# Layer 1 attention: the order of division and maximum on VectorE, and of exponential and output copy on ScalarE

**Profile.** The page is one execution under the profiler, slowest core; times in us unless marked ns, Lnnn a source line. Parts: engine busy times, 40 slices in busy tenths (PEclk is TensorE's granted clock), DMA queues, the critical chain, the costliest instruction groups (busy, mean ns, idle before and its releaser), DMA issues.

```text
span 4320.3 us, 57224 instructions
## 1 busy us (share of the span) xinstructions
PE 4138.9 (96%) x19812; PEld 3477.3 (80%) x19812; DVE 2763.8 (64%) x5000; ACT 1221.0 (28%) x1744; POOL 2234.4 (52%) x1784
## 2 busy tenths in 40 slices
PE   6898999999999899999988889999999999999998
PEld 6778987888888688888786679878888888888886
DVE  7675199999225787777633431899993116666665
ACT  2232012223322233332233421122222223333332
POOL 2322436787778654444341124457777776444440
PEclk8988999999999999999998989999999999999999
DMA  5652123333345898888532511233333338888883
GB/s 213 236 192 95 67 108 122 127 127 127 127 141 190 319 333 313 313 316 314 191 127 93 190 49 64 105 111 127 127 125 126 127 127 320 301 291 290 290 287 128
DMA packets 336632, 796.69 MB, mean 184 GB/s; under 512 B 71409, under 2 KB 73169, under 8 KB 335986
## 3 DMA queue, kind: packets, MB, share of 16 engines
q1 hardware_dynamic: 175248, 500.38, 32.5%
q10 hardware_dynamic: 83426, 159.68, 10.0%
q0 software_dynamic: 77824, 134.97, 9.4%
HBM read 640.41 MB, written 154.42 MB: 184 GB/s over the span
## 4 chain that ended last, share of the span: by engine, by line
PE 68%; POOL 14%; DVE 10%; issue 5%; ACT 1%; DMA 1%; SPq 0%; ACTq 0%; DVEq 0%; POOLq 0%
POOL gate_d L569 14%; PE acc L600 9%; PE acc L602 8%; PE acc L601 8%; PE aux L863 5%; PE aux L864 5%; PE aux L865 5%; PE acc L865 5%; PE acc L863 5%; PE acc L864 5%; PE acc L820 1%; PE acc L818 1%; PE acc L819 1%; PE aux L670 1%; PE aux L788 1%
## 5 line engine op out<-in xcount | busy, mean ns | idle before, releaser
L569 POOL DMA_INDIRECT gate_d<-gate_v,spot_i x1024 | 1161.2, 1134 | 430.9 <-issue 348.9
L600 PE MATMUL acc<-a_hi,w_hi 128*128 128x512 f32 (+1 forms) x3248 | 1187.2, 366 | 54.1 <-DVE a_lo L1408 32.4
L601 PE MATMUL acc<-a_lo,w_hi 128*128 128x512 f32 (+1 forms) x3248 | 1172.8, 361 | 0.0
L602 PE MATMUL acc<-a_hi,w_lo 128*128 128x512 f32 (+1 forms) x3248 | 1172.6, 361 | 0.0
L600 PEld LDWEIGHTS acc<-a_hi,w_hi 128*128 128x128 f32 x3248 | 615.2, 189 | 151.4 <-issue 51.4
L601 PEld LDWEIGHTS acc<-a_lo,w_hi 128*128 128x128 f32 x3248 | 615.1, 189 | 81.3 <-issue 0.5
L602 PEld LDWEIGHTS acc<-a_hi,w_lo 128*128 128x128 f32 x3248 | 614.6, 189 | 80.0
L1611 DVE TENSOR_TENSOR w_lo<-w_in,w_hi 128x1024 fp32r<-128x1024 f32 x224 | 273.7, 1229 | 463.7 <-ACT w_hi L1190 459.3
L536 POOL DMA_INDIRECT found<-in_v,where_i x256 | 324.0, 1265 | 456.7 <-DVE total L1796 402.4
L517 POOL CAST w_hi<-w_in 128x1024 fp32r<-128x1024 f32 (+1 forms) x89 | 95.9, 1078 | 728.1 <-DMA w_in<-in_wq 252.6
L1775 DVE TENSOR_TENSOR w_lo<-w_in,w_hi 128x1024 fp32r<-128x1024 f32 x256 | 313.0, 1224 | 232.1 <-ACT w_hi L1229 231.6
(11 more groups left out here) (257 smaller groups left out, 5995.0 us busy)
## 6 DMA issues: line engine op xcount, KB each, us to landing
w_in<-in_u SPq DMA_DIRECT2D x256, 512.0 KB, 4.2
w_in<-in_v SPq DMA_DIRECT2D x256, 512.0 KB, 4.4
gate_d<-zeros ACTq DMA_DIRECT2D x32, 2048.0 KB, 8.5
act_s<-l_out ACTq DMA_DIRECT2D x256, 256.0 KB, 2.0
ag<-act_s SPq DMA_DIRECT2D x256, 256.0 KB, 5.0
ag<-gate_d SPq DMA_DIRECT2D x256, 256.0 KB, 6.0
w_in<-in_in SPq DMA_DIRECT2D x32, 512.0 KB, 6.2
w_in<-in_wq SPq DMA_DIRECT2D x32, 512.0 KB, 3.4
```

Of the source, the lines that this page charges most:

```text
L569: pool.indirect_dma_start(gate_d[l], bass.IndirectOffsetOnAxis(ap=spot_i[:, n, k:k + 1], axis=0), gate_v[:, n, k:k + 1], None).then_inc(sp ...
L600: pe.matmul(out, wh, hi[:, k, n], start=(k == 0), stop=False)
L601: pe.matmul(out, wh, lo[:, k, n], start=False, stop=False)
L602: return pe.matmul(out, wl, hi[:, k, n], start=False, stop=(k == kt - 1))
```

**Timings so far.**

- time, median of three: 4313.72 us
- the profiled execution: its time, its span: 4322.15 us, 4320.3 us
- PE, DVE, ACT, POOL busy: 96%, 64%, 28%, 52% of the span
- the 40 units' divisions: 2333.5 to 2499.6 us
- 2380 to 2410 us: PE busy, granted clock: 27.70 of 30 us, 1.00
- 2410 to 2440 us: PE busy, granted clock: 25.04 of 30 us, 1.00
- 2470 to 2500 us: PE busy, granted clock: 24.34 of 30 us, 0.83
- ScalarE's read of the exponentials' sum, which follows them: 0.19 us
- rotation's first product, VectorE (L1426) x8 in layer 1: 0.68 us

**Computes.**

```python
def attend_blocked(q, k, v, scale, sink=None):
    ...
    def block(qblk):
        s = jnp.einsum('bqhgd,bkhd->bhgqk', qblk, k).astype(jnp.float32) * scale
        ...
            p = jax.nn.softmax(s, axis=-1)
        return jnp.einsum('bhgqk,bkhd->bqhgd', p.astype(v.dtype), v)
```

**Change tried.** On VectorE the division of a unit moves ahead of the maximum of the following one: maximum of v, division of v, maximum of v + 1, where it was maximum of v, maximum of v + 1, division of v. The rotation moves with the division of b = 1. On ScalarE the exponentials of unit v + 2 now stand ahead of the output copy of unit v.

```diff
@@ ScalarE
                     act.wait_ge(pt_done, NUNIT + v + 1)
                     act.activation(pt1[:, 0:n], flat1[:, 0:n], ACT.Copy).then_inc(pt_ready, 1)
-                    act.wait_ge(pv_done, NUNIT + v + 1)
-                    act.activation(y[rows, h // 2, b * P:(b + 1) * P], flat1[rows, 768:896], ACT.Copy)\
-                       .then_inc(pv_read, 1)
                 if u < NUNIT:
-                    h, b = divmod(u, NT)
-                    n, st = (P if b == 0 else T), stat[:, u % 2, :]
+                    n, st = (P if u % NT == 0 else T), stat[:, u % 2, :]
                     act.wait_ge(neg_ready, NUNIT + u + 1)
                     if u >= 2:
                         act.wait_ge(pt_done, NUNIT + u - 1)
                     act.activation(p_sb[:, u % 2, 0:n], flat0[u % 2][:, 0:n], ACT.Exp, bias=st[:, 1:2],
                                    scale=SCALE_C, accum_out=st[:, 2:3]).then_inc(s_read, 1)
+                if u >= 2:
+                    act.wait_ge(pv_done, NUNIT + v + 1)
+                    act.activation(y[rows, h // 2, b * P:(b + 1) * P], flat1[rows, 768:896], ACT.Copy)\
+                       .then_inc(pv_read, 1)
@@ VectorE
             turn_head(0)
-            for u in range(NUNIT + 2):
-                if u >= 2:
-                    v = u - 2
+            for u in range(NUNIT + 1):
+                if u >= 1:
+                    v = u - 1
```

**After the run.** The edit cost 1.1% of the run time.

The changed kernel took 4369.48 us (median of four runs, 4357.72 to 4373.12) beside 4317.85 us for the kernel before (four runs, 4313.51 to 4322.48): a ratio of 1.0112, with a 95% interval from 1.0095 to 1.0128. By that ratio it is slower by about 48 us (the medians are 51.6 us apart), and above the upper end of the predicted range, 4366 us.

What follows compares the result with a forecast made beforehand. The prediction took TensorE to bound the stage, with gaps before most transposes. Its terms, 29 + 6.5 − 6, gave about +30 us (some 0.7%), hence 4344 us, range 4330 to 4366.

Steps and rivals of the forecast that it cites:

- the rotation's delay: At b = 1 the rotation, ahead of the next maximum, waits for the permutation; transposes 4.1 us later, seven times, 29 us.
- shorter wait: Transposes wait for the output's copy behind the exponential: 0.6 us at b = 3 of heads 0-6, four in last; 6.5 us.
- time given back where GpSimd had slowed a division: Division of b = 4 now falls ahead of GpSimd's subtraction; about 1 us in six heads, about 6 us returned.
- A lower clock of TensorE: Could add to the loss as new gaps bring other stretches near the one at 0.83; no size given.
- the way to a faster kernel: Rotation's delay hidden under TensorE's key product, earlier divisions saving 0.6 us in some 15 units: near 4305 us; faster 0.04.

**Why the prediction was wrong in its size, and right in its direction.**

The prediction was 4344 us, about 30 us slower, from a range of 4330 to 4366; the kernel took 4369.48, slower by about 48 us in the trace, 42.1 of them in the stage that the change touches. The forecast's sum had three terms: the rotation's delay, a shorter wait in other units, and time given back where GpSimd had slowed a division. A lower clock of TensorE was named beside it, without a price.

**The main cause** is that VectorE's rotation of the next head's queries moved ahead of the next unit's maximum. There it waits for TensorE's permutation, and so holds back that maximum, the exponential that needs it, and whatever ScalarE has queued behind the exponential. In the whole change that is the output's copy, without which TensorE may not start the next transposes: TensorE waited 45.7 us for it in the stage, 2.3 before. With the rotation alone moved behind the maximum, the stage fell from 208.2 to 173.9 us (166.1 before the change), and the kernel took 1.0034 times as long as before instead of 1.0112.

**The rotation's delay, 4.1 us seven times, 29 us: right.** The interval between the transposes of b = 0 and b = 1 grew from 3.12 to 7.12 us in each of seven heads, 28.0 us.

**The step that failed: the clock stood in the text as something that "could add" and in the sum as nothing.** It was the second largest term. TensorE idled for 4.31 to 4.46 us in each of seven heads; the granted clock went from 1.00 to 0.50 (2.4 to 1.2 GHz) during the idle time and stayed there for the first 3.5 us of work, in every one of the seven. The units behind the gap took 7.14 us where they took 5.22 before, 13.4 us in all. With the gap filled by products that nobody reads, the transposes at the gap's end came just as late, and this term vanished: the units behind took 5.19 us, and 13.7 us less in the stage.

The trace of the kernel before held a price for it, inside the stretch of 30 us whose clock of 0.83 the prediction quotes. In the last head TensorE's gap for the division was 1.40 us, and behind it the clock stood at 0.50 for 8 us and five transposes, 0.76 us at full clock, took 1.33 us (the second line: stretch, its length, busy us and instructions of PE, PEld, DVE, ACT and POOL, granted clock, DMA share, GB/s):

```profile
2487.12 1.33 PE L1006 MATMUL aux<-ident,p_sb 128*128 128x128 f32 x5 [1.40 <-DVE p_sb L1911]
2488.00:2496.00 8.00, 7.55 (x24) 5.05 (x23) 1.60 (x4) 2.57 (x5) 0.00 (x0) 0.50 0.00 0
```

The interval b = 2 to 3 took 5.22 us there and 3.55 in the heads before it. An estimate from these two numbers, 1.67 us seven times, is 11.7 us, near the 13.4 measured. The Trainium skill, in "TensorE: Matmul & The Clock Gate", section "What's actually happening", says that the default state is the throttled one and that activity releases it. The trace agrees in that the clock stood at 0.50 for the first 3.5 us behind each of the seven long gaps and was 1.00 again after work had run; which state is the default it does not show.

**The shorter wait, 0.6 us eleven times, 6.5 us: the size of one was right, the count was not.** The interval of b = 2 to 3 grew by 0.57 us in seven heads, 4.0 us. The last head, counted with four such waits, gained and lost in about equal parts (+0.3 us). Two of its intervals grew by about 0.7 us each, but b = 2 to 3 shrank from 5.22 to 4.23, since it had run mostly at half the clock before and ran at 1.00 after. With ScalarE's new order alone, and VectorE's as before, the kernel took 1.0027 times as long.

**What comes back from GpSimd, 6 us: right in kind, too large.** Before the change GpSimd's subtraction stretched the division of b = 4 to between 2.32 and 2.53 us in five heads; the prediction counted six, at 1 us. In the other two it took 0.97 us and the interval was near 3.3 us already. The interval of b = 3 to 4 shrank from a mean of 3.86 to 3.29 us, 4.0 us in seven heads.

With the clock as the fourth, the terms are 28.0 + 13.4 + 4.3 − 4.0 us, and b = 4 to 0 adds 0.4: 42.1 us. The forecast had 29 + 0 + 6.5 − 6; that the last two came out 2 us too large each, with opposite signs, is luck.

The stage alone does not carry the time out of the predicted range: its 42.1 us on top of 4313.72 give 4356. Of the 13.7 us left, 4.1 are in the kernel before, whose four runs have a median of 4317.85. The other 9.6 lie outside the stage; in the profiled pair some 6 us do, and they arose ahead of the first maximum, where both programs are the same. In all six changed kernels the median time rose by more than the stage did, or fell by less, by 4 to 11 us. The stage of each is known from a single trace, and the starts of the stage lay up to 16 us apart. The cause of this remainder stays open.

**What the prediction gave as the way to a faster kernel** was that the rotation's delay would be hidden and the earlier divisions would pay. The delay was not hidden, but the divisions do pay. With VectorE's new order, the rotation behind the maximum, and ScalarE's copy left ahead of the exponential, the kernel took 0.9976 of before (0.9966 to 0.9986). The change contained a gain of 13.6 us of its stage, and two placings that each undid it: with the rotation back ahead of the maximum the stage took 188.3 us, with ScalarE's new order instead 173.9, where it took 152.5 without either and 166.1 before the change.

**What to carry to other kernels.**

When a block of instructions is moved forward in an engine's queue, look at everything that rides inside the block: here a rotation that waits for a third engine went along with the division, and stalled a maximum that had been ready. A copy that frees a buffer for TensorE should not stand behind an instruction that waits on another engine; undoing the order on ScalarE only handed the delay to another copy in its queue, and the cure was at the head of the chain. Where a change opens an idle gap of several microseconds on TensorE, price the work behind it at half the clock as well. Look in the trace before for a place where that has happened already, in windows of a few microseconds: a mean over 30 us hides it.

**What the runs showed of the hardware.**

TensorE's clock fell behind waits of one to a few microseconds inside a busy stage. Behind the gaps of 4.31 to 4.46 us it stood at 0.50 for the next 3.5 us. Behind a gap of 1.40 us in the last head of the kernel before it stood at 0.50 as well, and behind one of 1.85 us in the first head of the whole change with the rotation moved it was 0.51 over 3.5 us. The gaps of 0.88 to 1.02 us at b = 1, with TensorE's gap filled, left it at 1.00. The length of the gap alone does not settle it: before the change, gaps of 1.12 to 1.33 us at b = 4 stood in stretches where the clock was 1.00 (2380 to 2440 us is one).

With VectorE's new order and ScalarE's old one, the gap at b = 1 is about 3 us, and what it cost was uneven: the interval from b = 1 to b = 2 was 9.8 us in four heads and 11.0 to 11.2 in three, with the same work in it. The windows of one head of each kind, from 4.75 us behind the transposes, show the clock as the difference. A head of 9.82 us:

```profile
2461.65:2465.15 3.50, 3.43 (x15) 3.10 (x16) 1.36 (x5) 1.17 (x4) 0.00 (x0) 0.59 0.00 0
2465.15:2466.72 1.57, 1.57 (x9) 1.54 (x8) 0.46 (x1) 0.00 (x0) 0.00 (x0) 0.82 0.00 0
```

And the next head, of 11.16 us:

```profile
2486.52:2490.02 3.50, 3.43 (x13) 3.10 (x14) 1.10 (x3) 1.01 (x4) 0.00 (x0) 0.50 0.00 0
2490.02:2492.93 2.91, 2.91 (x11) 2.81 (x11) 0.72 (x2) 0.05 (x1) 0.00 (x0) 0.50 0.00 0
```
